# A hybrid attention and retention layer on 8 cores: more weight slots, moved quads and gate rows, a tile-wise last pass, one square per query tile, one attention chain

**Profile.** One profiled execution on the slowest core, in us unless ns is written; L12 is line 12 of the kernel. 1 busy time (PEld: TensorE's weight loads), 2 busy tenths in 40 slices (PEclk: granted clock), 3 DMA queues, 4 the chain that ended last, 5 costly groups with the idle time before them and its releaser, 6 DMA issues.

```text
span 3829.9 us, 52488 instructions; the slowest of 8 cores (3813.6 to 3829.9 us)
## 1 busy us (share of the span) xinstructions
PE 3429.5 (90%) x19697; PEld 1747.4 (46%) x19697; DVE 1054.0 (28%) x2533; ACT 800.8 (21%) x1918; POOL 222.7 (6%) x417
## 2 busy tenths in 40 slices
PE   1587877789799999899999999899998999989997
PEld 1243545465366565444444444444443444434443
DVE  1343232312566665313122113110021110210112
ACT  3233555554222222001011111100010000100000
POOL 0000000000000000000000000000000000000000
PEclk9898888899999999999999999999999999999998
DMA  9865424323233235899989998998889988899886
GB/s 202 154 129 100 87 56 87 67 51 65 47 67 59 50 64 110 175 161 200 197 159 189 201 177 149 223 163 152 148 152 212 163 152 148 152 219 163 152 148 134
DMA packets 99352, 525.32 MB, mean 137 GB/s; under 512 B 11744, under 2 KB 35232, under 8 KB 39968
## 3 DMA queue, kind: packets, MB, share of 16 engines
q0 software_dynamic: 61392, 422.60, 64.7%
q1 hardware_dynamic: 37712, 99.37, 8.1%
HBM read 902.53 MB, written 41.98 MB: 247 GB/s over the span
## 4 chain that ended last, share of the span: by engine, by line
PE 76%; DMA 14%; DVE 3%; ACT 3%; issue 3%; DVEq 0%; another core or an unknown queue 0%; ACTq 0%; POOL 0%; SPq 0%; POOLq 0%
PE pbk L295 75%; DMA sb_wsl<-w_in 3%; DMA sb_wsl<-w_u 3%; DMA sb_xsl<-x 2%; DMA sb_wsl<-w_out 2%; DMA sb_wsl<-w_mod 2%; ACT sb_sq L304 2%; DMA sb_wsl<-w_g 2%; PE pbk L298 1%; ACT sb_pT L302 1%; DMA sb_wsl<-w_br 1%; DVE sb_nw L313 1%; DVE sb_ont L310 0%; DVE sb_nw L316 0%; DVE sb_nw L308 0%
## 5 line engine op out<-in xcount | busy, mean ns | idle before, releaser
L295 PE MATMUL pbk<-sb_hT,sb_wsl 128*128 128x512 bf16 x7296 | 1618.4, 383 | 51.0 <-DMA sb_wsl<-w_u 20.4
L295 PEld LDWEIGHTS pbk<-sb_hT,sb_wsl 128*128 128x128 bf16 x7296 | 715.4, 99 | 917.0 <-issue 94.9
L295 PE MATMUL pbk<-sb_wsl,sb_hT 128*128 128x256 bf16 (+1 forms) x2688 | 496.9, 336 | 38.9 <-ACT sb_hT L302 11.7
L295 PE MATMUL pbk<-sb_wsl,sb_hid 128*128 128x512 bf16 x2112 | 456.3, 379 | 0.0
L295 PEld LDWEIGHTS pbk<-sb_wsl,sb_hT 128*128 128x128 bf16 x2688 | 264.8, 102 | 182.0 <-issue 80.7
L295 PEld LDWEIGHTS pbk<-sb_wsl,sb_hid 128*128 128x128 bf16 x2112 | 206.7, 98 | 249.2
L313 DVE TENSOR_TENSOR sb_hid<-pbk,sb_su 128x512 bf16<-128x512 f32 x132 | 91.1, 691 | 815.0 <-PE pbk L295 815.0
L302 ACT ACTIVATE sb_su<-pbk 128x512 bf16<-128x512 f32 x132 | 78.8, 597 | 806.3 <-PE pbk L295 806.3
L302 ACT ACTIVATE sb_pT<-pbk 128x512 bf16<-128x512 f32 x416 | 224.3, 601 | 90.7 <-PE pbk L295 90.5
L295 PE MATMUL pbk<-sb_qT,sb_kT 128*128 128x512 bf16 (+1 forms) x448 | 170.3, 402 | 72.7 <-ACT sb_pT L302 71.7
L313 DVE TENSOR_TENSOR sb_tB<-pbk,sb_bcg 128x512 f32<-128x512 f32 x96 | 66.1, 689 | 508.7 <-PE pbk L295 508.7
(11 more groups left out here) (137 smaller groups left out, 2097.6 us busy)
## 6 DMA issues: line engine op xcount, KB each, us to landing
sb_wsl<-w_in POOLq DMA_DIRECT2D x84, 1024.0 KB, 12.9
sb_wsl<-w_g POOLq DMA_DIRECT2D x66, 1024.0 KB, 10.6
sb_wsl<-w_u POOLq DMA_DIRECT2D x66, 1024.0 KB, 10.3
sb_wsl<-w_d POOLq DMA_DIRECT2D x60, 1024.0 KB, 10.1
sb_wsl<-w_mod POOLq DMA_DIRECT2D x48, 1024.0 KB, 10.1
sb_wsl<-w_ba POOLq DMA_DIRECT2D x24, 1024.0 KB, 14.1
sb_wsl<-w_br POOLq DMA_DIRECT2D x24, 1024.0 KB, 15.0
sb_wsl<-w_out POOLq DMA_DIRECT2D x24, 1024.0 KB, 12.4
```

The lines of the kernel that those rows point to most:

```text
L295: K.op("pe", lambda: nc.tensor.matmul(out, lhsT=lhsT, rhs=rhs, start=start, stop=stop), reads, writes)
```

**Old kernel.**

| what | value |
|---|---|
| time, median of 3 runs | 3829.09 us (3825.6 to 4125.67) |
| the profiled execution: its time, and the span of its slowest core | 3830.98 us, 3829.9 us |
| busy: TensorE, VectorE, ScalarE | 3429.5 us (90%), 1054.0 us (28%), 800.8 us (21%) |
| mean granted TensorE clock, slowest core | 0.960 |
| attention groups, from piece to like piece of the chain of waits | 485.27 to 635.78, to 789.44, the last to 904.49 us |
| TensorE waits after 905 us for DMAs of w_out, w_in, w_br | 14.7, 7.3, 2.5 us |
| the longest of these waits, for any weight after 905 us | 5.6 us |
| TensorE waits for the transpose of the gate rows (`gst`) | 11.6 us, once |
| the last matmul ends; the span ends | 3805.7 us; 3829.9 us |
| DMA share in 2400:2500, 2900:3000, 3400:3500 us | 1.02 each |

**Reference program.**

```python
def layer(x, mod, ...):                       # per core: 1024 latent + 2 x 256 context tokens, D = 2048
    sh_a, sc_a, g_a, sh_f, sc_f, g_f = jnp.split(mod, 6, axis=-1)   # mod = silu(c) @ w_mod + b_mod
    h = rms_norm(x, norm_a) * (1.0 + sc_a) + sh_a
    mix, k_a, v_a, s_f, s_b = token_mixer(h, w_in, ...)
    x = x + g_a * mix
    h = rms_norm(x, norm_f) * (1.0 + sc_f) + sh_f
    x = x + g_f * ((silu(h @ w_g) * (h @ w_u)) @ w_d)               # D_FF = 5632
    return x, k_a, v_a, s_f, s_b              # the caller applies one final rms_norm to x

def token_mixer(h, w_in, ...):
    q_a, k_a, v_a, q_r, k_r, v_r, g_r, gate_a, gate_r = jnp.split(h @ w_in, IN_OFFSETS, axis=-1)
    q_a, k_a = per_head_rms_norm(q_a), per_head_rms_norm(k_a)       # 16 and 4 heads of 128
    # latent tokens: 2-D rotary on q and k, and 512 cached keys and values beside their own
    o_a = attention(q_a, k_a, v_a)
    # bidirectional retention, 8 heads, key 128, value 256, chunks of 128; o_r normalised per head
    o_r = norm(retention(q_r, k_r, v_r)) * ret_norm * silu(g_r)
    merged = sigmoid(gate_a) * (o_a @ w_ba) + sigmoid(gate_r) * (o_r @ w_br)
    return merged @ w_out, k_a, v_a, s_f, s_b
```

**Change tried.** Six things change. (1) `wload` rotates through a list of slots; one slot is added after the merge of the first block and a sixth ahead of the FFN. (2) The last quad of retention heads 6 and 7 is held over like that of the others, and the transpose and store of the gate rows come one head later; the load of the attention output (`load_oa(0)`) and what depends on these buffers move into the chain of head 7. (3) In the last FFN block the last 512 columns are computed one tile of 128 tokens at a time, each with its own normalisation and stores in two halves. (4) In `z_front` four squares with accumulation become one square into fp32 and one sum on VectorE, and the logarithm and exponential of the root come later (`z_rstd`). (5) The attention output's copy from PSUM moves from ScalarE to VectorE. (6) The four attention groups become one generator, so that the value products of a group's last quad run beside the next group's scores.

```diff
+        wlist = [0, 1, 2, 3]
         def wload(parts, s=None):
             if s is None:
-                s = wrot[0] % 4
-                wrot[0] += 1
+                s = wlist[wrot[0] % len(wlist)]
+                wrot[0] = (wrot[0] + 1) % len(wlist)
...
+        def wadd(name, kb, old):
+            wsl.append(r(name, kb, [128, 4096], BF16))
+            wbuf.append(Buf())
+            wsem.append(K.dsem(name))
+            K.inherit([wbuf[-1]], old)
+            wlist.insert(wrot[0], len(wsl) - 1)
...
-        sq = r("sq", 32.5, [128, 512], BF16)
+        sq = r("sq", 102, [128, 512], F32)
-        t2 = [r(f"t2{i}", 100 + 2 * i, [128, 512], F32) for i in range(2)]
+        t2 = r("t2", 100, [128, 512], F32)
...
-            for g in range(4):
-                gs = slice(g * 128, (g + 1) * 128)
-                ACT(sq[:, gs], bk[:, gs], AF.Square, [bkb], [sqb, ssqb[p2]], accum_out=ssq[:, p2, (i % 2) * 4 + g:(i % 2) * 4 + g + 1])
+            ACT(sq[:], bk[:], AF.Square, [bkb], [sqb])
...
-            if i % 2 == 1:
-                ACT(rst[:, p2, :], ssq[:, p2, :], AF.Ln, ...)
-                ACT(rst[:, p2, :], rst[:, p2, :], AF.Exp, ...)
+            RSUM(ssq[:, p2, (i % 2) * 4:(i % 2) * 4 + 4], sq[:].rearrange("p (g d) -> p g d", g=4), [sqb], [ssqb[p2]])
             return i
+        def z_rstd(i):
+            p2 = (i // 2) % 2
+            ACT(rst[:, p2, :], ssq[:, p2, :], AF.Ln, [ssqb[p2]], [rstb[p2]], scale=1.0 / 128, bias=EPS)
+            ACT(rst[:, p2, :], rst[:, p2, :], AF.Exp, [rstb[p2]], [rstb[p2]], scale=-0.5)
...
+                        if k0 + 2 * step == 16 and ready is not None and t % 2 == 0:
+                            z_rstd(ready[0])
+                            rated = True
...
                 if ready is not None and t % 2 == 0:
+                    if not rated:
+                        z_rstd(ready[0])
+                    rated = False
                     for a in range(2):
                         z_scale(ready[0] + a, ready[1] + a, kout)
...
-        def attn_gen(g):
+        def attn_gen():
             units = []
-            for hl in range(4):
+            for g in range(4):
+                for hl in range(4):
...
-                    CPA(oS[un % 2][:], tpv[:, 0:512], [tbb], [oSb[un % 2]])
+                    CPV(oS[un % 2][:], tpv[:, 0:512], [tbb], [oSb[un % 2]])
...
+        attn = attn_gen()
         for g in range(4):
...
-            weave(attn_gen(g), 104.0, fill, ft)
+            if g < 3:
+                weave(itertools.islice(attn, 96 if g == 0 else 104), 96 if g == 0 else 104, fill, ft)
+            else:
+                weave(attn, 104 + 8, fill, ft)
...
-            if h < 6:
-                held_last.append(last)
-            else:
-                last()
+            held_last.append(last)
...
             if h == 0:
                 mod_rows()
+            elif h == 1:
+                mod_rows_out()
...
-        load_oa(0)
         c0 = C_gen(0, True)
-        weave(chain_gen(7), CHAIN_W, first14(), 14 * 3.46)
+        c7 = chain_gen(7)
+        weave(itertools.islice(c7, 5), 5.8, firstc(2), 2 * 3.46)
+        K.inherit(oaBb, qrb[0] + qfb[0] + qbwb[0] + krb[0] + flat(sgb[0]))
...
+        load_oa(0)
+        weave(c7, CHAIN_W - 5.8, firstc(12), 12 * 3.46)
+        K.inherit(mTb[0:10], vrb[1] + DCb)
+        for _ in range(2):
+            next(c0)
+        held_last.pop()()
...
         for v_ in c0:
             pass
+        wadd("wsl9", 108, orSb + sgrb[1])
...
+        def last_pass(b):
+            n = 3
+            ws = [wload([(wt("w_d", 6 * n + kc), 0)]) for kc in range(6)]
+            for t in range(4):
+                for n_ in range(3):
+                    fn_mult(t, n_)
+            for t in range(4):
+                bk, bkb = pbk[4 + t], pbb[4 + t]
+                for k in range(44):
+                    slot, wb = ws[k // 8]
+                    wv = wview(slot, 0, 8 if k < 40 else 4, 512)
+                    MM(bk[:], hid[:, k, t * 128:(t + 1) * 128], wv[:, k % 8, :], k == 0, k == 43, [wb, hidb[k]], [bkb])
+                down_evict(b, n, t, bk, bkb)
+                fn_mult(t, n)
+                y_ = row_rstd([t])
+                r0 = b * 512 + t * 128
+                TS(x1[:, t, 0:1024], x1[:, t, 0:1024], y_[:, 0:1], None, ALU.mult, None, ...)
+                DMA("sp", y_d[r0:r0 + 128, 0:1024], x1[:, t, 0:1024], ylsem[t][0], x1b[t][0:2], [], is_out=True)
+                ACT(x1[:, t, 1024:2048], x1[:, t, 1024:2048], AF.Identity, ..., scale=y_[:, 0:1])
+                DMA("sp", y_d[r0:r0 + 128, 1024:2048], x1[:, t, 1024:2048], ylsem[t][1], x1b[t][2:4], [], is_out=True)
+
+        wadd("wsl10", 68, mTb)
         for b in range(3):
...
-            ffn_down(b)
-            y_out(b)
+            ffn_down(b, range(4 if b < 2 else 3))
+            if b < 2:
+                y_out(b)
+            else:
+                last_pass(b)
```

More of the change, by code:

```diff
@@ L1 @@
+import itertools
 import math
@@ L555, in build @@
         pTb = [Buf() for _ in range(NPT)]
-        utb, t2b, qbb, osbb, oSb = ([Buf() for _ in range(n)] for n in (4, 2, 4, 2, 2))
-        ssqb, rcpb = [Buf(), Buf()], [Buf(), Buf()]
+        utb, qbb, osbb, oSb = ([Buf() for _ in range(n)] for n in (4, 4, 2, 2))
+        t2b = Buf()
+        ssqb, rstb, rcpb = [Buf(), Buf()], [Buf(), Buf()], [Buf(), Buf()]
         oSsem = [K.dsem(f"oS{i}") for i in range(2)]
@@ L563, in build @@
         K.inherit(flat(kTb) + vb, xb[0:4])
-        K.inherit(utb + t2b, xnb[0:2])
+        K.inherit(utb + [t2b], xnb[0:2])
         kpair = wpair("w_in", win_idx(2048), 7)
@@ L638, in z_front @@
             if t < 8:
-                tt_, ttb = t2[i % 2], t2b[i % 2]
+                tt_, ttb = t2, t2b
                 TT(u3, z3, tab[:, 0, t, :].unsqueeze(1).to_broadcast([128, 4, 128]), ALU.mult, [bkb, tabb], [ub])
@@ L649, in z_front @@
                 TT(u3, z3, qkb[:, ni, :].unsqueeze(1).to_broadcast([128, 4, 128]), ALU.mult, [bkb, cb], [ub])
-            if i % 2 == 1:
-                ACT(rst[:, p2, :], ssq[:, p2, :], AF.Ln, [ssqb[p2]], [ssqb[p2]], scale=1.0 / 128, bias=EPS)
-                ACT(rst[:, p2, :], rst[:, p2, :], AF.Exp, [ssqb[p2]], [ssqb[p2]], scale=-0.5)
-            return i
+            RSUM(ssq[:, p2, (i % 2) * 4:(i % 2) * 4 + 4], sq[:].rearrange("p (g d) -> p g d", g=4), [sqb], [ssqb[p2]])
+            return i
+        def z_rstd(i):
+            p2 = (i // 2) % 2
+            ACT(rst[:, p2, :], ssq[:, p2, :], AF.Ln, [ssqb[p2]], [rstb[p2]], scale=1.0 / 128, bias=EPS)
+            ACT(rst[:, p2, :], rst[:, p2, :], AF.Exp, [rstb[p2]], [rstb[p2]], scale=-0.5)
         def z_scale(i, t, kout):
@@ L658, in z_scale @@
             u3 = ut[i % 4][:].rearrange("p (g d) -> p g d", g=4)
-            TT(qb[i % 4][:].rearrange("p (g d) -> p g d", g=4), u3, rv, ALU.mult, [utb[i % 4], ssqb[p2]], [qbb[i % 4]])
+            TT(qb[i % 4][:].rearrange("p (g d) -> p g d", g=4), u3, rv, ALU.mult, [utb[i % 4], rstb[p2]], [qbb[i % 4]])
             if kout and t >= 8:
-                TT(u3, u3, rv, ALU.mult, [utb[i % 4], ssqb[p2]], [utb[i % 4]])
+                TT(u3, u3, rv, ALU.mult, [utb[i % 4], rstb[p2]], [utb[i % 4]])
                 DMA("sp", nk_d[(t - 8) * 128:(t - 7) * 128, :], ut[i % 4][:], utsem[i % 4], [utb[i % 4]], [], is_out=True)
@@ L675, in proj_gen @@
         def proj_gen(pair, tiles, tab, tabb, ni, dstT, dstTb, banks, kout=False, pre=0, mods=(), step=4):
-            ready, scaled = None, None
+            ready, rated, scaled = None, False, None
             for t in tiles:
@@ L706, in proj_gen @@
                     yield 0.8
-            yield 0.0
+            yield 1.2
+            z_rstd(ready[0])
+            yield 1.0
             for a in range(2):
                 z_scale(ready[0] + a, ready[1] + a, kout)
-            yield 0.0
+            yield 1.0
             z_trans(ready[0], ready[1], pool_bank(banks), dstT, dstTb)
@@ L798, in build @@
         pti = [0]
-        def attn_gen(g):
-            qt, qtb = qT[g % 2], qTb[g % 2]
+        def attn_gen():
             units = []
-            for hl in range(4):
[L804 to L808, removed]
+            for g in range(4):
+                for hl in range(4):
+                    for qi in range(2):
+                        ents = [("S", g, hl, qi, kt) for kt in list(range(8)) + list(range(12, 16))]
+                        if qi == 0:
+                            ents += [("P", g, hl, 0, j) for j in range(2)]
+                        units.append(ents)
             steps = []
@@ L818, in emit_score @@
             def emit_score(ix):
-                u, (kind, hl, qi, kt) = steps[ix]
+                u, (kind, g, hl, qi, kt) = steps[ix]
+                qt, qtb = qT[g % 2], qTb[g % 2]
                 bk, bkb = pbk[ix % 3], pbb[ix % 3]
@@ L828, in emit_score, with quad_items @@
                            True, True, [kTb[g][kk]] + qtb[hl][8 + 2 * s:10 + 2 * s], [bkb])
-            def quad_items(hl, blk, kts, slots):
```

(81 more changed lines are left out.)

**Forecast.** TensorE was taken to bound the kernel, busy 90% of the span, its clock falling where it waits. Attention 70, merge and FFN 35, retention 20 and tail 10 sum to 135 us: 3829 - 135 = 3694, predicted 3700 us, range 3650 to 3760.

**After the run.** The edit saved 2.7% of the run time.

| what | before | changed |
|---|---|---|
| time of each run | 3825.6, 3825.94, 3829.09, 4125.67 us | 3721.24, 3722.31, 3963.46, 4046.13 us |
| the profiled execution: its time, span of its slowest core | 3830.98 us, 3829.9 us | 3722.31 us, 3721.2 us |
| spans of the eight cores | 3813.6 to 3829.9 us | 3685.6 to 3721.2 us |
| busy TensorE, VectorE, ScalarE (slowest core) | 3429.5, 1054.0, 800.8 us | 3377.6, 1116.0, 726.1 us |

One of the four runs before and two of the four changed ones fell in a slower state, in which the cores of one half of the chip show a lower granted clock (0.88 to 0.91 for 0.97 to 0.98 in the two changed ones), and runs in that state are left out of all that follows. The changed kernel then takes 3721.24 and 3722.31 us, and the ratio of its time to that of the kernel before is **0.9725, 95% interval 0.9697 to 0.9754**: 2.75% faster, some 105 us.

A forecast was written before the change was run, and what follows sets the result against it.

The forecast's parts named there:

- attention: Attention groups: one square, later root, output copy on VectorE and no drain between groups give back two thirds, 70 us.
- retention: Retention: holding over the last quad and moving the gate rows' transpose remove most of 18.7 and 11.6 us; taken as 20 us.
- the weight slots: Merge and FFN: extra slots cut waits for w_u and w_g (35 us), with w_out and the rest 60; taken as 35 us.
- a gap of 35 us: Attention: some 35 us a group, three times, come from four small squares and accumulator reads between exponentials on ScalarE.
- VectorE, named as what might come to pace the projections: Attention: VectorE takes the sums, was busy only 27%, but could pace the projections; part of the allowance for slower times.
- take some back: Retention: the later load of the attention output may take back some of the gain; no separate size given.
- The forecast's premise: Merge and FFN: between bursts of about 11 us a DMA share of about 0.9 lets the added weight slots fill.
- Tail: After the last matmul: 24 us to the end; normalising tile by tile leaves about 13; taken as 10 us.
- The fear that the last pass with its six slots would stall TensorE: Last pass: part of the slower case, with late load and longer VectorE chain, about 3870 us; slower by over 2% 0.03.

**Why the prediction came out right in its total and wrong in its parts.**

The measured time, 3721 to 3722 us with a ratio of 0.9725, lies 22 us above the 3700 forecast and inside its range of 3650 to 3760. The main cause of the gain is attention: from its first to its last exponential the median core took 562.8 us before and 469.0 us with the change, 94 us less, and with nothing but the four small squares of a tile put back 59 us of that were lost again. Of the four terms of the sum, attention was 24 us too small, and retention (forecast 20, measured 3) and the weight slots (forecast 35, measured 10) together 42 us too large. That the total came out so close is in part luck, since these errors mostly cancel.

**Attention, forecast 70 us, measured 94.** The reading was that ScalarE holds up the exponentials: a tile of the query projection put four squares of 278 ns and four accumulator reads of 194 ns, 1.9 us in all, between them. That is the main cause of the measured gain. With the four squares put back alone, the span of the exponentials went from 469.0 to 527.9 us, TensorE's wait for exponentials from 34.9 to 73.7 us, and the ratio of the kernel to the one before from 0.9725 to 0.9858. Putting the output copy back on ScalarE cost 13 us of this span, separating the groups 10 us. The term was too small because two thirds of a gap of 35 us was taken, in the three groups that have a query projection beside them. With everything changed but the groups kept apart, these three gave back 26, 30 and 28 us and the last one 2 (slowest cores, 104 exponentials each), some four fifths of the gap, and the chain added the 10 us. The forecast had also put the whole gap down to the squares; with them put back alone the two middle groups lost about 22 of the 34 us that each had gained. Half of the gain came through the clock: over the four groups TensorE did the same instructions in 408 us busy where it had taken 458, at a granted clock of 0.98 to 0.99 in the middle groups where it had been 0.85 to 0.86, between the levels of 1.2 and 2.4 GHz. VectorE, named as what might come to pace the projections, was busy 48% there and held nothing up for long: TensorE's waits for VectorE in attention were at most 5.9 us in total for any one tile.

**Retention, forecast 20 us gained, measured 3.** The stretch from the last exponential to the first square of the output projection, which ends with the first merge block, got 21 us longer, but 24 us of that belong to the new weight slot (below): with the slot's turn put last the stretch took 836.6 us, where the kernel before took 839.5. The step was that two waits go: TensorE's for the last quad of a head (the outputs of its last four chunks, normalised on VectorE), 18.7 us, and for the transpose of the gate rows, 11.6 us. They did: the quad's fell to 4.1 us, and the gate rows' went entirely, though 5.4 us of that returned as a wait for the states in the same head. The step that failed is the price of what pays for it, the later load of the attention output, which was to "take some back" and was given some 10 us: TensorE waited 12.7 us for it where it had not waited. With the quad of the head before the last and the load put back where they were, the stretch was 13 us shorter, although the quad's wait came back to 7.5 to 11.4 us. Both repairs together would by their sum, an estimate, leave this stretch some 16 us under the kernel before, near the forecast; no run has both.

**Weight slots in merge and FFN, forecast 35 us, measured 10:** 34 us gained in the median core after the first square of the output projection, 24 us lost ahead of it. In the FFN the reading held: its stretches are 38 us shorter (8.4 + 29.7), and within them TensorE's waits for w_u and w_g fell from 35.3 to 9.4 us on the slowest cores. No run takes the slots out of the FFN alone, so that share rests on these waits. The forecast counted a new slot as 6.9 us of matmuls held ready, two as 14 us, and left out when a slot's memory comes free; that is the step that failed. The code gave each new slot the next turn, while the memory it took over was still being read by the last instructions of the block before; GpSimd stood 28.0 and 28.8 us, and TensorE then waited 15.4 us for w_out and 13.1 us for w_g. With the last turn in place of the next, one line, both waits were gone, the stretch up to the first square took 836.6 us for 860.9, and the kernel 3687 to 3695 us, a ratio of 0.9662. The Trainium skill, "DMA: Bandwidth & Descriptors", section "Anatomy of one DMA — SWDGE (gpsimd) path", says that a semaphore is waited for on the issuing sequencer before dispatch; the trace agrees, with 28.02 us of standing and then five loads issued within 2.73 us.

In the merge itself the fifth slot moved the shortage rather than removed it: more weight loads in flight slowed the load of the retention output, which TensorE then awaited for 2.4 to 27.0 us, on one core more than on another. With the fifth slot added only ahead of the FFN no core waited for it, and the slowest core's stretch from the first square of the output projection to the first silu of the FFN was as long as with five slots (666 against 665 us). That kernel took 3692 us, a ratio of 0.9669, because the first of the two stops of GpSimd was gone with the slot (837.2 us up to the first square for 860.9). The forecast's premise, that between bursts a DMA share of about 0.9 lets the slots fill, fits the FFN; in the merge the share was 0.93 to 1.02 in every 100 us from 1800 to 2300 us before the change, and there was little to fill with. Since the metric is the slowest core, the spread that this brought (spans from 3686 to 3721 us, where they had been from 3814 to 3830) cost more than the median shows.

**Tail, forecast 10 us, measured 12** on the slowest cores: 24.2 us from the last matmul to the end before, 12.1 us with the change (10.6 us of it behind the last square; the rest counts with the FFN's 38 above). The fear that the last pass with its six slots would stall TensorE did not come true: its waits for w_d are 1.5 us in all.

By the medians of the cores the parts add up to 116 us, on the slowest cores of the two profiled executions to 109 us. What stays open is the last 12 of attention's 94 us (the later root, or the parts together), and by what rule the weight loads and the load of the retention output share the DMA engines.

**What to carry to other kernels.**

Look for what stands between the instructions that feed the bottleneck on an engine that executes in order: 1.9 us of small instructions a tile on a ScalarE busy 52% cost 59 us, and about half of what attention lost showed not as waiting but as a lower granted TensorE clock (0.85 to 0.86 for 0.98 to 0.99 in its middle groups). When a buffer is added to a rotation on memory that is still in use, give it the last turn, or the queue stops for all the others behind it. Deeper prefetch of one stream where the DMA engines are full takes time from another stream, so look at the slowest core and at loads that were never late before.

**What the runs showed of the hardware that was not expected.**

A load of 1 MB from DRAM on SyncE's queue (the retention output) took up to 93.7 us from issue to landing beside the changed kernel's weight stream with five slots, and up to 67.7 us with the fifth slot left out of the merge, while the changed kernel's weight loads of 1 MB in the same stretch landed in 13 to 23 us in the median. The Trainium skill, "DMA: Bandwidth & Descriptors", section "Queues, rings and completion order", says that each DMA engine goes round the queues that have work, packet by packet; no run here shows the turns themselves, only that this load took longer when the weight queue was kept fuller.

For the same instructions TensorE was busy 49 us less in attention once its waits were shorter, at a granted clock of 0.98 to 0.99 in the middle groups for 0.85 to 0.86: about half of what the waits cost did not show as waiting at all.
